# The low parts of two weight granules move from VectorE to GpSimd

### Which function is being tuned?

```python
def second_block(x, ...):
    ...
    for i in range(DEPTH_2):
        g = norm_gains[i]
        f = swiglu(rmsnorm(h, g[0]), ffn_gate[i, 0], ffn_up[i, 0], ffn_down[i, 0])
        h = h + MACARON * rmsnorm(f, g[1])
        mix = hybrid_mixer(rmsnorm(h, g[2]), ...)
        h = h + rmsnorm(mix, g[3])
        f = swiglu(rmsnorm(h, g[4]), ffn_gate[i, 1], ffn_up[i, 1], ffn_down[i, 1])
        h = h + MACARON * rmsnorm(f, g[5])
        gate = jax.nn.sigmoid(rmsnorm(h, g[6]) @ w_ple_gate[i])
        h = h + rmsnorm((p[i].astype(h.dtype) @ w_ple[i]) * gate, g[7])
    return h
```

### What was edited?

GpSimd makes the low parts of granules `g0 + 2` and `g0 + 3` in the entries of feed-forward and mixer, each after the granule before it has been counted; VectorE no longer makes them, and waits for their count before it makes that of `g0 + 4`.

```diff
@@ class Entry
+    def pool(self, pool):
+        for g in (self.g0 + 2, self.g0 + 3):
+            pool.wait_ge(self.kit.w_split, g)
+            self.kit.w_make_lo(pool, g)
+
     def dve(self, dve, made):
         kit, leave = self.kit, self.leave
-        makes = {3: lambda: kit.w_make_lo(dve, self.g0 + 2), KD + 6: lambda: kit.w_make_lo(dve, self.g0 + 3)}
+        makes = {}
@@ class Ffn
     def pool(self, pool):
+        self.entry.pool(pool)
         self.exit.pool(pool)
...
                 self.entry.dve_rstd(dve, 0)
+                dve.wait_ge(kit.w_split, g0 + 4)
                 kit.w_make_lo(dve, g0 + 4)
```

### What does the profiler show before the change?

The page is one execution under the profiler, slowest core; times in us unless marked ns, Lnnn a source line. Parts: engine busy times, 40 slices in busy tenths (PEclk is TensorE's granted clock), DMA queues, the critical chain, the costliest instruction groups (busy, mean ns, idle before and its releaser), DMA issues.

```text
span 2954.9 us, 42766 instructions
## 1 busy us (share of the span) xinstructions
PE 2833.1 (96%) x17332; PEld 2348.9 (79%) x17332; DVE 1557.9 (53%) x2610; ACT 1138.1 (39%) x1885; POOL 243.4 (8%) x272
## 2 busy tenths in 40 slices
PE   6999989799999999999999999999999999999997
PEld 3865889778788888878888888788888788888886
DVE  5744466554454434856644435744436865544346
ACT  4333444242342223456422324522324564422234
POOL 0000064400000000200000000000000201000001
PEclk8999999999999999999999999999999999999998
DMA  6112000022232233311232332232333301323321
GB/s 241 65 64 79 1 9 4 15 79 95 91 100 94 99 104 110 105 40 44 86 100 94 99 107 81 84 100 93 100 107 105 97 30 51 100 93 100 100 93 58
DMA packets 69779, 244.93 MB, mean 83 GB/s; under 512 B 8464, under 2 KB 10640, under 8 KB 68944
## 3 DMA queue, kind: packets, MB, share of 16 engines
q1 hardware_dynamic: 69584, 242.21, 25.0%
HBM read 234.70 MB, written 3.15 MB: 80 GB/s over the span
## 4 chain that ended last, share of the span: by engine, by line
PE 66%; DVE 5%; ACT 1%; issue 1%; DVEq 0%; ACTq 0%
PE pair L247 20%; PE pair L249 20%; PE pair L248 20%; PE pair L2630 2%; PE pair L2659 2%; DVE work_at L333 1%; PE pair L2669 1%; DVE residual L339 1%; DVE h_lo_at L344 1%; DVE rstd_at L529 1%; DVE w_lo_at L190 1%; PE pair L392 0%; ACT w_hi_at L182 0%; PE pair L547 0%; PE pair L398 0%
## 5 line engine op out<-in xcount | busy, mean ns | idle before, releaser
L247 PE MATMUL pair<-h_hi_at,w_hi_at 128*128 128x512 f32 (+1 forms) x2112 | 782.1, 370 | 26.4 <-DVE h_lo_at L344 21.7
L248 PE MATMUL pair<-h_lo_at,w_hi_at 128*128 128x512 f32 (+1 forms) x2112 | 769.5, 364 | 0.0
L249 PE MATMUL pair<-h_hi_at,w_lo_at 128*128 128x512 f32 (+1 forms) x2112 | 769.4, 364 | 0.0
L182 ACT ACTIVATE w_hi_at<-w_raw 128x1024 fp32r<-128x1024 f32 x340 | 358.7, 1057 | 873.5 <-PE pair L249 862.2
L190 DVE TENSOR_TENSOR w_lo_at<-w_raw,w_hi_at 128x1024 fp32r<-128x1024 f32 x340 | 430.2, 1265 | 311.8 <-ACT w_hi_at L182 311.7
L247 PEld LDWEIGHTS pair<-h_hi_at,w_hi_at 128*128 128x128 f32 x2112 | 400.1, 189 | 108.0 <-DVE h_lo_at L344 30.5
L248 PEld LDWEIGHTS pair<-h_lo_at,w_hi_at 128*128 128x128 f32 x2112 | 400.7, 190 | 62.6 <-issue 0.5
L249 PEld LDWEIGHTS pair<-h_hi_at,w_lo_at 128*128 128x128 f32 x2112 | 400.4, 190 | 62.8
L2384 DVE TENSOR_TENSOR work_at<-pair,rstd_at 128x512 f32<-128x512 f32 x176 | 121.3, 691 | 350.5 <-PE pair L249 350.3
L247 PE MATMUL pair<-a_hi_at,w_hi_at 128*128 128x512 f32 (+1 forms) x792 | 290.1, 366 | 0.0
L248 PE MATMUL pair<-a_lo_at,w_hi_at 128*128 128x512 f32 (+1 forms) x792 | 289.4, 365 | 0.0
(11 more groups left out here) (428 smaller groups left out, 3880.2 us busy)
## 6 DMA issues: line engine op xcount, KB each, us to landing
w_raw<-in_weights SPq DMA_DIRECT2D x431, 512.0 KB, 3.4
residual<-in_x SPq DMA_DIRECT2D x1, 2048.0 KB, 10.6
cos_sin_at<-rope_table SPq DMA_DIRECT2D x2, 1024.0 KB, 4.8
by_sin_at<-delta_at SPq DMA_DIRECT2D x32, 64.0 KB, 2.0
by_sin_at<-kd_at SPq DMA_DIRECT2D x32, 64.0 KB, 2.0
out<-residual SPq DMA_DIRECT2D x16, 128.0 KB, 1.7
q_wide<-in_ctx SPq DMA_DIRECT2D x1, 1024.0 KB, 12.9
rope_table<-zb SPq DMA_DIRECT2D x1, 1024.0 KB, 4.2
```

The costliest lines, as they stand in the source:

```text
L182: eng.activation(self.w_hi[:, g % self.split].rearrange("p k n -> p (k n)"), self.w_raw[:, slot], ACT.Copy).then_inc(self.w_hi_ready, 1)
L247: pe.matmul(out, sh, mh, start=start, stop=False)
L248: pe.matmul(out, sh, ml, start=False, stop=False)
L249: return pe.matmul(out, sl, mh, start=False, stop=stop)
```

### How fast was the old version?

| | |
|---|---|
| median of 3 runs | 2960.45 us (2960.32 to 2962.74) |
| span of the profiled execution | 2954.9 us |
| TensorE busy | 2833.1 us, 96% |
| VectorE busy | 1557.9 us, 53% |
| ScalarE busy | 1138.1 us, 39% |
| GpSimd busy | 243.4 us, 8% |
| mean granted clock of TensorE | 0.986 of full speed |

### Faster or slower?

About level: a run takes 0.42% more time than it did.

| | kernel before | changed kernel |
|---|---|---|
| median | 2960.39 us (4 runs, 2959.46 to 2962.74) | 2971.7 us (4 runs, 2966.95 to 2975.3) |
| profiled execution: own time, span | span 2954.9 us | 2974.42 us, span 2972.6 us |

The changed kernel is slower: ratio 1.0042 on record, 95% interval 1.003 to 1.0054. The medians differ by 11.3 us, and their quotient is 1.0038.

The account below looks back on a forecast made before the run. VectorE was taken to set the pace in the entries, with TensorE hardly idle. A gain of 5.7 us in five entries less 0.7 us in the first made 5.0 us, so 2955.5 us, range 2950.5 to 2961.

Parts of the forecast that it names:

- VectorE paces the entries: In the sublayers' entries, the chain of waits runs through VectorE, with two low parts in series, 1.14 and 1.13 us.
- taking the subtractions from it gains about 1.1 us in each of five: Five entries behind another sublayer: of 2.3 us removed from VectorE, 1.1 us counts in each, 5.7 us in all.
- less 0.7 us in the first: Very first entry, not limited by VectorE: TensorE waits up to 1.7 us longer for the third granule; 0.7 us taken.
- GpSimd is idle there: In the entries GpSimd has no work, so it can take both subtractions from VectorE.
- its longer subtraction is hidden by slack: In the later entries slack hides GpSimd's subtraction of 1024 columns, estimated at some 2.9 us.
- the fourth granule's subtraction only keeps the squares on time: Later entries: of the 2.3 us removed, only 1.1 us counts; the fourth granule's part just keeps the squares on time.
- The way to slower that was named: GpSimd's subtraction takes 4.5 us, VectorE's neighbours run at half speed: 0.5 us an entry, 3 first; 2966 us; slower by over 0.2%: 0.10.

### Why was the prediction wrong?

The main cause of the slowdown: GpSimd's subtraction and VectorE's instructions with two SBUF inputs do not run side by side. An entry is the first part of a sublayer, in which TensorE multiplies 16 half tiles of activations, one after the other, by three granules of weights; VectorE prepares each half tile. In the five entries that follow another sublayer each of GpSimd's ten subtractions, 2.3 to 2.8 us long, stopped the next such VectorE instruction until it had ended: a scaling of 0.48 us took 2.60 us, an addition of 0.42 us took 1.07 us. With GpSimd filling zeros for about as long, in the same place and with the same count, the kernel took 2952.5 us against 2958.1 us before, 5.6 us faster; with the subtractions it was 11.3 us slower (2971.7 against 2960.4 us). A fill writes the same tile and reads nothing, so these some 17 us are the price of the subtraction's reading, with the lower clock that came along with the holds, in so far as the zeros themselves changed nothing for TensorE.

- The forecast said that VectorE paces the entries, and that taking the subtractions from it gains about 1.1 us in each of five, 5.7 us, less 0.7 us in the first: right as far as the fills show it. With them the five later stretches became 6.3 us shorter and the first 0.45 us longer, 5.8 us in all against 5.0 us.
- It said that GpSimd is idle there, so its longer subtraction is hidden by slack: this is the step that failed. GpSimd's own time was roughly sized (2.9 us forecast, 2.50 us measured on the mean), and TensorE waited for the third granule's late low part only 1.3 us in each mixer. But the forecast counted GpSimd's work as free for VectorE. The third granule's subtraction took VectorE 1.2 us in its own hands; on GpSimd it held VectorE for 2.60 - 0.48 = 2.1 us in the entry of layer 0's second feed-forward. In place of the gain of 5.7 us the five entries lost 10.8 us, 7.5 us of it by the holds, net of the subtraction that VectorE was spared ahead of the fifth half tile (an estimate from the durations of the held instructions).
- It said that the fourth granule's subtraction only keeps the squares on time, so that its place does not matter: wrong for the moved one. On VectorE it stood at step 14, behind the fifth half tile, which TensorE waits for. GpSimd begins it as soon as ScalarE has the high part, right beside that half tile. Moving this part alone made the kernel 8.3 us slower.
- The way to slower that was named, both engines slowing each other while they subtract, was the right kind of cause; its 2966 us were too low and its chance of 0.10 too small. It was priced as half speed, 0.5 us in each later entry and 3 us in the first, while the records show a full stop, 1.4 to 3.0 us lost in each later entry and 0.75 us in the first.
- What no term had: TensorE's clock. In the changed kernel's mixer of layer 0 the granted clock of the ten microseconds around the held instructions was 0.74, against 1.00 before. Its levels are 1.2 and 2.4 GHz, so such a mean is a mixture of both. In the two entries where the clock stayed at 1.00 as before, the holds alone cover the loss (1.43 and 1.50 us); in the three where it was lower than before, 1.1 to 1.3 us more were lost. In two equal entries of the kernel with the fourth granule alone on GpSimd, with equal waits, the one with a mean clock of 0.83 cost 1.36 us more than the one at 1.00. But in the two mixers of the kernel with the third alone, 0.83 and 1.00 made no difference (260.23 and 260.28 us). So how much of the loss is the clock's own is not shown.

The stretch of the changed kernel's first mixer, by ten microseconds, shows holds and lower clock together (columns: stretch and us, then busy us and instructions of PE, PEld, DVE, ACT, POOL, then the granted clock, DMA share, GB/s; the kernel before first):

```profile
1170.00:1180.00 10.00, 7.34 (x57) 6.18 (x55) 9.96 (x22) 5.42 (x13) 0.22 (x2) 1.00 0.79 309
```

```profile
1177.00:1187.00 10.00, 7.49 (x38) 6.62 (x38) 9.96 (x18) 5.42 (x13) 5.30 (x4) 0.74 0.80 313
```

TensorE seems equally busy in both, 7.34 and 7.49 us, but gets through 38 matmuls in place of 57, in part at the lower clock; VectorE shows 9.96 us of work in both, but 18 instructions in place of 22. A held instruction is counted as busy, so the share of busy time hides the hold; the number of instructions and the longest duration of a line show it.

What stays open: why the clock fell in some of these entries and not in others (with the third granule alone on GpSimd it stayed at 1.00 in the first mixer and fell in the second), what it costs by itself, and whether smaller subtractions on GpSimd would hold VectorE for less.

### What carries over to other kernels?

Before work goes from VectorE to an idle GpSimd, look at the operands on both sides: if GpSimd reads SBUF and VectorE's neighbouring instructions take two tensors from SBUF, GpSimd's time is VectorE's time: for the third granule 1.4 to 2.2 us, where VectorE itself needed 1.2 us. The place counts as much as the length: the moved work holds VectorE where GpSimd comes to it, not where it stood in VectorE's program, and here that was ahead of what TensorE waits for. A low share of busy time on GpSimd doesn't say that its time is free. After such a move, look in the timeline for single instructions of a line that end just behind one of the other engine's, not at means or shares.

### What was not expected of the hardware?

- The hold is total and lasts to the end of GpSimd's instruction: VectorE's instructions ended 0.27 to 0.29 us behind it, beside all ten subtractions of the five later entries. Fills of GpSimd (0.95 us for 1024 columns) held nothing: the longest scaling beside them took 0.49 us.
- GpSimd's subtraction of 1024 columns took 2.34 us at the shortest, 1.9 times VectorE's 1.22 us; where it began while VectorE was at an instruction with two SBUF inputs, up to 2.84 us (begun at 1176.94, beside a scaling begun at 1176.74): the hold works both ways.
